# Inputs of the latent and of the grouped attention layer, each made in one block

### Which function is being tuned?

```python
def mla_mixer(h, cos, sin, w_in, q_norm, kv_norm, w_uq, w_ukv, w_out):   # 8 heads
    cq, ckv, k_rope = jnp.split(h @ w_in, [512, 768], axis=-1)           # 512, 256, 64 columns
    q = (rmsnorm(cq, q_norm) @ w_uq).reshape(bsz, s, 8, 128 + 64)
    kv = (rmsnorm(ckv, kv_norm) @ w_ukv).reshape(bsz, s, 8, 128 + 128)
    q_nope, q_rope = jnp.split(q, [128], axis=-1)
    k_nope, val = jnp.split(kv, [128], axis=-1)
    q_rope, k_rope = apply_rope(q_rope, ...), apply_rope(k_rope, ...)
    ...   # causal softmax attention, scale 192 ** -0.5, then @ w_out

# grouped attention: h is 512 tokens (256 of context, 256 latent), width 1024
# q: 8 heads of 128 from the latent tokens; k, v: 2 heads of 128 from all 512
# q and k: rmsnorm over the 128 of a head with a gain, then rotation (latent tokens only)
# softmax(q k / sqrt(128)) v, not causal, then @ w_out
```

### What was edited?

The latent layer's projections, norms and rotations become one block (`latent_inputs`), with the tiles in another order: low-rank keys and values, rope key, low-rank queries, then keys, values, queries (their rope tiles first). The squares are taken as the tiles leave PSUM, and the sums, widenings and turns of TensorE stand between the tiles. The aside group that stood in the norm block goes into the attention (one product per head). The grouped layer's inputs likewise become one block (`grouped_inputs`); there the queries are not divided by their norm: the factor of each query row (`q_rows`) is given to the softmax as its scale, and the gain of the queries goes into the rotation matrix (`turn_q`) and the cosine product. The layout of three weight arrays and the order of the stream follow.

```diff
-    def attention(self, heads, n_keys, scale, scores, value, out, causal, hosted=0):
+    def attention(self, heads, n_keys, scale, scores, value, out, causal, hosted=0, rows=None):
...
+                            v.tensor_tensor(top[h % DEPTH], top[h % DEPTH], rows[:, 1, h * TT:(h + 1) * TT], ALU.mult
+                                            ).then_inc(topped.sem, 1)
...
-                                               bias=top[h % DEPTH][:, qt:qt + 1], scale=scale,
+                                               bias=top[h % DEPTH][:, qt:qt + 1],
+                                               scale=scale if rows is None else rows[:, 0, h * TT + qt:h * TT + qt + 1],
...
+    def latent_inputs(self, c, entry, low, q, kn, vt):
...
+            @block.tensor
+            def _(pe):
+                def sums_of(which, evicted):
+                    i, x, ks = count[which]
+                    pe.wait_ge(free.sem, f0 + evicted)
+                    for t in range(TT):
+                        for k in range(len(ks)):
+                            ins = mm(ps[:, 5, 2 * i + t:2 * i + t + 1], x[:, k, t * P:(t + 1) * P], self.ones[:, 0:1],
+                                     start=(k == 0), stop=(k == len(ks) - 1))
+                    ins.then_inc(counted.sem, 1)
+                def widen(which, out):
+                    pe.wait_ge(diagonals.sem, diagonals0 + i + 1)
+                    mm(out, self.ones, x[:, 0, :], start=True, stop=True).then_inc(widened.sem, 1)
+                def turn(i, x, evicted):
+                    pe.wait_ge(free.sem, f0 + evicted)
+                    if i >= 2:
+                        pe.wait_ge(shifted_made.sem, shifted0 + i - 1)
+                    mm(turned_to(i), c["rot"], x, start=True, stop=True).then_inc(turned.sem, 1)
+                entry.tensor_norm(pe)
+                for m in range(N_L):
...
+                    if m == 2:
+                        sums_of("kv", 2)
+                    if m == 3:
+                        turn(0, low[:, 6, :], 3)
+                    if m == 4:
+                        widen("kv", ps[:, 6, 0:T])
+                for n, (kind, i, u, at, last, quiet) in enumerate(tiles):
...
+                    if kind == "key" and i == 0:
+                        sums_of("q", N_L)
+                    if kind == "key" and i == MLA_H - 2:
+                        widen("q", ps[:, 5, T:2 * T])
+                    if kind == "query" and 1 <= i <= N_R:
+                        turn(i, q[:, 8 + i - 1, :], m)
...
-        self.linear_parts(self.split, 7, KT, self.latent_part, lambda m: low[:, m, :], entry)
+        self.latent_inputs(c, entry, low, q, kn, vt)
...
-        self.linear(12, 4, low, slice(0, T), lambda m: q[:, m, :])
-        self.close_aside()
-        self.linear(MLA_H, 2, low[:, 4:6, :], slice(0, T), lambda m: kn[:, m, :])
-        self.linear_tokens(MLA_H, 2, low[:, 4:6, :], range(TT), lambda m: vt[:, :, m * P:(m + 1) * P])
-        self.rope(q[:, 8:12, :], c["rot"], c["cos"], c["sin"])
-        self.rope(low[:, 6:7, :], c["rot"], c["cos"], c["sin"])
...
-                       lambda h: o[:, h, :], True)
+                       lambda h: o[:, h, :], True, 8)
...
+    def grouped_inputs(self, c, entry, q, k, vt, q_rows):
...
+                def query_turn(m):
+                    pe.wait_ge(free.sem, f0 + m + 1)
+                    if m >= 2:
+                        pe.wait_ge(q_shifted.sem, shifted0 + m - 1)
+                    for t in range(TT):
+                        mm(ps[:, 7, m * TT + t:m * TT + t + 1], q_sq[:, m % 2, t * P:(t + 1) * P], self.ones[:, 0:1],
+                           start=True, stop=True)
+                    mm(turned_to(m), turn_q, q[:, m, :], start=True, stop=True).then_inc(q_turned.sem, 1)
...
+                for m in range(GQ_H):
...
+                    if m:
+                        query_turn(m - 1)
+                for g in range(GQ_KV):          # keys, 512 columns
...
+                    if g == 0:
+                        query_turn(GQ_H - 1)
+                    else:
+                        key_counts(g - 1)
+                for g in range(GQ_KV):          # values
...
+                        if g == 0 and t == 0:
+                            key_counts(GQ_KV - 1)
+                        if g == 0 and t == TK - 1:
+                            key_widths()
+                        if g == 1 and t == 1:
+                            key_turn()
...
-        self.linear_parts(self.split, GQ_H, KT, self.latent_part, lambda m: q[:, m, :], entry)
+        self.grouped_inputs(c, entry, q, k, vt, q_rows)
...
-        self.linear(GQ_KV, KT, self.hT, slice(0, TA), lambda m: k[:, m, :])
-        self.linear_tokens(GQ_KV, KT, self.hT, range(TA // P), lambda m: vt[:, :, m * P:(m + 1) * P])
...
-        self.head_norms([(flat(q), c["qk_g"][:, 0:1]), (flat(k), c["qk_g"][:, 1:2])], 7)
...
-        self.rope(q, c["rot"], cos, sin)
-        self.rope(k[:, :, LAT], c["rot"], cos, sin)
...
-         ("ada_0", 0, 8), ("mla_in", 0, None), ("ada_0", 8, 12), ("mla_uq", 0, None), ("mla_ukv", 0, None), ("mla_out", 0, None),
+         ("ada_0", 0, 8), ("mla_in", 0, None), ("mla_ukv", 0, None), ("mla_uq", 0, None), ("ada_0", 8, 12), ("mla_out", 0, None),
```

More of the change, by code:

```diff
@@ L1214, in _ @@
                         dve.wait_ge(self.dve_done.sem, self.dve_done.up())
-                        v.tensor_scalar(top[h % DEPTH], top[h % DEPTH], -scale, None, ALU.mult).then_inc(topped.sem, 1)
+                        if rows is None:
+                            v.tensor_scalar(top[h % DEPTH], top[h % DEPTH], -scale, None, ALU.mult).then_inc(topped.sem, 1)
+                        else:
+                            v.tensor_tensor(top[h % DEPTH], top[h % DEPTH], rows[:, 1, h * TT:(h + 1) * TT], ALU.mult
+                                            ).then_inc(topped.sem, 1)
                     if h >= 1:
@@ L1229, in _ @@
                 for h in range(heads + 3):
-                    if hosted and h == heads // 2 + 2:
+                    if hosted > 8 and h == heads // 2 + 2:
                         self.keep_row(act, hosted0 // 8)
@@ L1257, in attention @@
             if hosted:
+                groups = range(hosted0 // 8, (hosted0 + hosted) // 8)
                 @block.sync
                 def _(sp):
[L1260 to L1263, removed]
+                    for j in groups:
+                        self.fetch_group(sp, j)
+                        if j != groups[-1]:
+                            self.store_row(sp, j)
+                self.groups_hosted(groups[0], len(groups))
         for x in base:
@@ L2472, in peer, with _, high, take @@
         work.close()
+    def latent_inputs(self, c, entry, low, q, kn, vt):
+        nc, ps, A = self.nc, self.ps, self.arena
+        v, s, mm = nc.vector, nc.scalar, nc.tensor.matmul
+        split, slots = self.split, self.split.shape[1]
+        mark = A.at
+        N_L, N_Q, N_R = 7, 4, 4
+        order = (4, 5, 6, 0, 1, 2, 3)
+        sq, sq_kv, shifted, rows = A.take(N_Q, T), A.take(2, T), A.take(2, T), A.take(2 * TT)
+        used, free, done = self.unit_used, self.bank_free, self.dve_done
+        hi_done, mul_done, kv_ready, q_ready, turned, shifted_made = self.a, self.c, self.b, self.d, self.e, self.f
+        counted, inverted, rooted, diagonals, widened = self.summed, self.inverted, self.rooted, self.diagonals, self.widened
+        u0, f0, t0 = self.n_used, free.n, self.tile_done.n
+        hi0, mul0, turned0, shifted0 = hi_done.n, mul_done.n, turned.n, shifted_made.n
+        counted0 = counted.n
+        inverted0, rooted0, diagonals0, widened0 = inverted.n + 1, rooted.n + 1, diagonals.n + 1, widened.n + 1
+        later = [(MLA_H, 2, "key"), (MLA_H, 2, "value"), (N_R + MLA_H, 4, "query")]
+        tiles, u, quiet = [], N_L, 0
+        for n, kt, kind in later:
+            for i in range(n):
+                last = (i + 1) * kt % TPU == 0
+                quiet += not last
+                tiles.append((kind, i, u + i * kt // TPU, i * kt % TPU, last, quiet))
+            u += n * kt // TPU
+        N_U = u
+        count = {"kv": (0, sq_kv, (4, 5)), "q": (1, sq, (0, 1, 2, 3))}
+        turned_to = lambda i: ps[:, 4 + i % 2 * 2, 0:T]
+        with self.block() as block:
+            @block.sync
+            def _(sp):
+                entry.sync_begin(sp)
+                self.stream(sp, N_U)
+                entry.sync_end(sp)
+            @block.tensor
[9 more added lines that the diff above has]
+                def widen(which, out):
+                    i, x, ks = count[which]
+                    pe.wait_ge(diagonals.sem, diagonals0 + i + 1)
[7 more added lines that the diff above has]
+                for m in range(N_L):
+                    pe.wait_ge(used.sem, u0 + m + 1)
+                    pe.wait_ge(free.sem, f0 + m + 1 - BANKS)
+                    w = split[:, m % slots]
+                    for k in range(KT):
+                        col = slice(k * P, (k + 1) * P)
```

(165 more changed lines are left out.)

158 lines of the change are left out of this document (added).

### What does the profiler show before the change?

The page is one execution under the profiler, slowest core; times in us unless marked ns, Lnnn a source line. Parts: engine busy times, 40 slices in busy tenths (PEclk is TensorE's granted clock), DMA queues, the critical chain, the costliest instruction groups (busy, mean ns, idle before and its releaser), DMA issues. The chain is left out here.

```text
span 3703.3 us, 53943 instructions
## 1 busy us (share of the span) xinstructions
PE 3345.4 (90%) x20396; PEld 2856.8 (77%) x20396; DVE 2143.0 (58%) x4090; ACT 1442.5 (39%) x2236; POOL 41.7 (1%) x66
## 2 busy tenths in 40 slices
PE   6987899999999788999999998899887999968897
PEld 4855799998888667999997887577545887756797
DVE  4522489875887613799757887333774343243453
ACT  3311444444555423444444554332233322233443
POOL 0000000000000000000000000000110000000000
PEclk7988999999999879999999999898988999978898
DMA  5465576556778524666557776323541332220353
GB/s 180 149 235 182 183 218 202 171 177 198 242 242 242 176 89 147 201 197 184 175 180 234 242 241 210 110 73 115 198 154 46 96 96 91 86 62 18 114 168 122
DMA packets 225063, 596.58 MB, mean 161 GB/s; under 512 B 27424, under 2 KB 97440, under 8 KB 224576
## 3 DMA queue, kind: packets, MB, share of 16 engines
q1 hardware_dynamic: 220656, 588.17, 51.3%
q10 hardware_dynamic: 4176, 5.29, 0.4%
HBM read 558.16 MB, written 35.19 MB: 160 GB/s over the span
## 5 line engine op out<-in xcount | busy, mean ns | idle before, releaser
L2288 PE MATMUL ps<-h_split,split_layer 128*128 128x256 f32 x6144 | 773.7, 285 | 10.2 <-DVE split_layer L2077 10.2
L2288 PEld LDWEIGHTS ps<-h_split,split_layer 128*128 128x128 f32 x6144 | 747.6, 192 | 13.1 <-DVE split_layer L2077 13.1
L2434 PE MATMUL ps<-split_layer,h_split 128*128 128x512 f32 x3072 | 702.0, 391 | 13.9 <-DVE h_split L2418 13.9
L2434 PEld LDWEIGHTS ps<-split_layer,h_split 128*128 128x128 f32 x3072 | 580.4, 189 | 135.0 <-DVE split_layer L2401 14.2
L750 PE MATMUL ps<-h_parts_ffn,split_ffn 128*128 128x512 f32 (+1 forms) x2112 | 381.6, 342 | 16.5 <-DVE split_ffn L716 8.5
L750 PEld LDWEIGHTS ps<-h_parts_ffn,split_ffn 128*128 128x128 f32 x2112 | 330.9, 192 | 67.9 <-issue 16.8
L2077 DVE TENSOR_TENSOR split_layer<-ring,split_layer 128x1024 fp32r<-128x1024 f32 x256 | 311.7, 1219 | 79.5 <-ACT split_layer L2216 77.9
L2401 DVE TENSOR_TENSOR split_layer<-ring,split_layer 128x1024 fp32r<-128x1024 f32 x256 | 313.7, 1225 | 0.1
L716 DVE TENSOR_TENSOR split_ffn<-ring,split_ffn 128x1024 fp32r<-128x1024 f32 x132 | 160.4, 1225 | 252.3 <-ACT split_ffn L694 244.4
L2224 ACT ACTIVATE kept_layer<-ps 128x256 f32<-128x256 f32 x256 | 98.4, 384 | 458.4 <-PE ps L2288 458.4
L2383 ACT ACTIVATE split_layer<-ring 128x1024 fp32r<-128x1024 f32 x256 | 267.6, 1045 | 4.5 <-PEq L458 4.5
(11 more groups left out here) (584 smaller groups left out, 3816.4 us busy)
## 6 DMA issues: line engine op xcount, KB each, us to landing
ring<-in_experts SPq DMA_DIRECT2D x512, 512.0 KB, 3.8
ring<-in_mod SPq DMA_DIRECT2D x96, 512.0 KB, 4.6
ring<-in_ada SPq DMA_DIRECT2D x96, 512.0 KB, 4.4
ring<-in_ffn_in SPq DMA_DIRECT2D x88, 512.0 KB, 3.6
hidden_layer<-kept_layer SPq DMA_DIRECT2D x256, 128.0 KB, 2.0
x_sb<-hidden_layer SPq DMA_DIRECT2D x256, 128.0 KB, 3.8
ring<-in_ffn_out SPq DMA_DIRECT2D x44, 512.0 KB, 3.7
ring<-in_peer_q SPq DMA_DIRECT2D x32, 512.0 KB, 3.7
```

What stands on the lines that cost most here:

```text
L2288: ins = nc.tensor.matmul(ps[:, 4 + j % 2, 0:T], w[:, part, c], self.hsplit[:, moving, k, :], start=(k == 0 and n == 0), stop=(k == KT - 1 ...
L2434: ins = nc.tensor.matmul(ps[:, 2 * t + h, :], wsplit(j, a)[:, t * P:(t + 1) * P], w[:, b, h * 512:(h + 1) * 512], start=(j == 0 and n == 0 ...
```

### How fast was the old version?

| what | value |
|---|---|
| time, median of 3 (lowest to highest) | 3698.39 us (3697.35 to 3701.38) |
| profiled execution: own time / span | 3705.07 us / 3703.3 us |
| granted TensorE clock, mean of the span | 0.933 |
| busy: PE / PEld / DVE / ACT | 3345.4 / 2856.8 / 2143.0 / 1442.5 us |
| latent layer: start of its entry, of its scores, of its output projection | 1264.1, 1360.3, 1401.2 us |
| grouped layer: start of its entry, of its scores, of its output projection | 3264.1, 3379.0, 3418.3 us |

### Faster or slower?

Run time went down by 1.3%.

The changed kernel takes 3648.1 us (median of 4, 3646.78 to 3650.51) against 3699.1 (median of 4, 3697.35 to 3701.38): ratio 0.9865, 95% interval 0.9852 to 0.9878, that is 45 to 55 us less. The forecast was 3650 in a range of 3635 to 3668.

A forecast was written before the change was run, and what follows sets the result against it. TensorE was taken to bound both stretches, with its waits and the low clock after them to be saved: latent 18 + 7 = 25 us, grouped 24 + 2; 3698.4 - 51 = 3647, with stalls 3650 us, range 3635 to 3668.

The forecast's parts named there:

- Latent inputs: Latent layer, last product of the first projection to the scores: 60 us become 42 in one block, so 18 us go.
- Latent attention: Latent attention, entered from a busy block, runs at full clock with the eight modulation products: 34 us against 41, 7 less.
- Grouped inputs: Grouped layer, end of query products to scores: 67 us become 43 (keys and values 28.5, sums and turns 12, end 2), 24 less.
- The widening of the query rows vanishes into the softmax scale: Grouped inputs: TensorE no longer widens the query rows, as the softmax scale takes their factor; no separate size given.
- Grouped attention: Grouped layer's attention: 2 us less, as the first scores start warm.
- Stalls: Waits on ScalarE and VectorE look hidden behind key and query tiles; a few us kept, 3647 becoming 3650.
- The way to slower: Joined blocks: small sums and turns halve the clock in half of 120 us, costing 60 us, giving 3708; slower: 0.03.

### Why was the prediction right?

Right, and for the reason it gave: the time went where TensorE waited at block ends, norms and rotations, and where it ran at the low clock behind such waits. The main cause of the 51 us is that TensorE no longer pauses: in the two stretches from the first weight product to the scores its idle time fell by 28.8 us, from 34.7 to 5.9 (15.8 + 18.9 to 2.2 + 3.7). Its busy time there fell by 17.0 us more, through the higher clock, through work that was dropped (grouped layer) and through the modulation products that moved on (latent layer, 1.9 us). With the latent layer joined alone the kernel took 3676.5 us against 3695.3, with the latent stretches as in the full change and the grouped ones as before; so the two gains are separate.

- **Latent inputs, forecast 18 us less: 18.9.** The forecast added full-clock work, twelve column sums at 0.25 us, seven wide products at 0.43 and one block end of 1.3. It held: a column sum measured 0.24 us, a wide product between the query tiles 0.43, the block end 0.9.
- **Latent attention, forecast 7 us less: 2.3.** This is the mis-sized step. The forecast was 34 us, of 28 for work at full clock, 2 for the eight modulation products and 4 for waiting, against 41; the products were priced by their old time in bulk (1.92 us). The clock did what was forecast: it rose from 0.72 to 1.00, and with a block of unused VectorE work put ahead of the attention, so that TensorE paused 5.9 us, it fell to 0.73 and the attention took 12.3 us more. But the eight products cost about 9 us: issued one at each head, each held TensorE for 1.04 us, while four together took 1.06. Issued four at a time, at two heads, the attention took 31.8 us instead of 38.6. With the two bundles of about 1.06 us taken off, the attention alone is some 29.7 us at full clock, 11 below the old one (an estimate from these times); the lone products gave 9 of them back. The waiting was mis-sized too, the other way: TensorE is idle 0.9 us of the 38.6, not 4, which hid 3 of the 7 us that the products cost beyond their price.
- **Grouped inputs, forecast 24 us less: 26.9.** The prices held: a query tile with two sums and a turn took 3.72 us (forecast 2.85 + 0.93), keys and values 28.4 (forecast 28.5). All sums, turns and wide products of the block took 10.5 us where about 12 were allowed, and the block end 1.0 where 2 were.
- **"The widening of the query rows vanishes into the softmax scale": right, and bounded.** With the queries' norm left out of the old kernel, the grouped stretch fell by 12.5 us of the 28.4, and TensorE's idle time hardly at all (18.9 to 18.75). Dropped work is therefore less than half of the grouped gain. Of the 11.7 us by which TensorE's busy time fell, some 4.5 are the widening itself (8.11 us for queries and keys in the old kernel, 3.64 for the keys alone with the queries' norm left out); most of the rest is work that was kept and now runs at the high clock: the 24 column sums went from 8.61 to 6.3 us, the widening of the keys from 3.64 to 1.88, their rotation from 2.05 to 1.03.
- **Grouped attention, forecast 2 us less: 1.6**, at a clock of 1.00 instead of 0.94.
- **Stalls, allowed with 3 us:** none was found; the waits of TensorE inside the joined blocks name only the entry of the layer, the second unit of weights and the block end.
- **The way to slower, small products that let the clock sink, did not come:** the joined blocks ran at 0.95 and 0.89, and the low part of that lies in their first two tiles. In the grouped block the clock was 0.50 from 3248.58 to 3265.38 us, over a first tile that waited for its input piece by piece and a second that ran without a break, and 1.00 from there to the scores, with nearly all of the small products in between.

The errors of 5 us (latent attention) and 3 us (grouped inputs) had opposite signs, and the 3 us kept for stalls were not needed; so it is partly luck that the total came within 2 us.

### What carries over to other kernels?

Where a matrix engine waits at block ends for short norms and rotations, spread those into the stream of tiles: the pause is saved, and so is the slow stretch behind it, which here cost more than the pause: with TensorE paused 4.9 us longer ahead of the latent attention, the attention took 12.3 us more. Price a moved piece of work by how it will be issued in its new place: eight products that took 1.9 us together took about 9 when they were dealt out singly. Compare stage by stage in the traces; the untouched first 440 us alone moved by up to 13 us between executions.

### What did the runs show of the hardware?

- Four products with 32 stationary columns each, in four different strips of PSUM partitions, run together: 1.06 us for four, 1.04 for one. The Trainium skill, page "TensorE: Matmul & The Clock Gate", Part 3, section "Measured speedup vs the span model", gives 2.38 times for three tiles of 32 columns (M=32, N=512) in its measurements; here four give 3.9 times (4 x 1.04 / 1.06), by these two times.
- A softmax scale read from a column of SBUF makes the exponential slower by a little: 0.78 us for 512 columns where the constant scale took 0.69. The two records below are of the kernel after and of the kernel before. The Trainium skill, page "ScalarE: Activation LUTs", section "What ACT_TABLE_LOAD costs", gives about 93 ns for each such operand; the trace agrees (0.09 us). What it costs the whole was not measured; ScalarE is busy 24.2 of the 37.7 us of that attention, TensorE 35.3.

```profile
3327.88 0.78 ACT L1252 ACTIVATE arena_block_layer<-ps,arena_block_layer 128x512 f32<-128x512 f32 x1
```

```profile
3384.21 0.69 ACT L1248 ACTIVATE arena_block_layer<-ps,arena_block_layer 128x512 f32<-128x512 f32 x1 [4.01 <-DVE arena_block_layer L1215]
```

- A pause of 5.9 us of TensorE was followed by 27.2 us at the low level of the clock (1.2 GHz), although TensorE was busy for all of them; then the clock stood at the high level (2.4 GHz). The rows are of the changed kernel with a block of unused VectorE work ahead of the latent attention, and split that attention in two (columns: length, busy time of PE, PEld, DVE, ACT and POOL, granted clock, DMA). The kernel before shows the same: behind 6.8 us with 1.2 us of work, its attention ran at 0.50 from 1360.3 to 1383 us, with TensorE busy 22.69 of the 22.70, and at 0.99 from there on; its mean of 0.72 is a mixture of the two levels. What decides when the clock comes back isn't shown by these runs.

```profile
1345.68:1372.90 27.22, 27.22 (x64) 14.37 (x65) 5.01 (x21) 5.30 (x18) 0.00 (x0) 0.50 0.07 20
1372.90:1396.54 23.64, 22.71 (x107) 13.66 (x105) 6.33 (x27) 9.09 (x33) 0.00 (x0) 1.00 0.20 67
```
